# Group loop of a fused decoder layer: q, k/v and gate columns as paired blocks in token layout, weighted values in two f32r passes

## The chip, the cores and the metric

The kernel runs as one program on one core of one Trainium2 chip. The metric is the device time of one execution in microseconds (us). Before the change three executions take 1397.42 us in the median (1395.48 to 1399.1). The engines are PE (matrix products, with PEld for the loading of the stationary operand), DVE (vector work), ACT (scalar and activation work), POOL and SP. Each has its own instruction queue that runs strictly in order, and engines wait for each other by semaphores.

## The reference, cut to what matters

One decoder layer on 512 tokens of 1024 channels, in float32. A normalised input `h` is multiplied with one wide matrix `w_in`; its columns feed two mixers that run over the same four groups:

```
h = rms_norm(x);  q, k.., v.., g_nsa, z, xbc, dt, gate_a, gate_b = split(h @ w_in)
# A: attention, per group 4 heads of 64; per head three branches
s = (rms_norm(q) * k_gain...) @ rms_norm(k)^T - slope * distance      # causal
o = g0 * softmax(s_cmp) @ v_cmp + g1 * softmax(s_sel) @ v_sel + g2 * softmax(s_win) @ v_win
# B: Mamba-2, per group 8 heads of 64
xbc = silu(conv4(xbc));  y = ssd_chunked(x, dt, a, B, C) + d * x
y   = rms_norm(y * silu(z)) * norm_w
merged = sigmoid(gate_a) * (o @ w_proj_a) + sigmoid(gate_b) * (y @ w_proj_b)
x = x + merged @ w_out;   x = x + conv-GLU-FFN(rms_norm(x))
```

With 512 tokens the selected blocks are all blocks and the window covers all tokens, so both branches are plain causal attention over 512 keys.

## The kernel before, in words

**Products.** A float32 operand is split into a high and a low part of PE's reduced format f32r, and a product of two is three passes: high by high, low by high, high by low (L481, L482, L483 in `ktile`). A weight unit is 1024 rows by 128 columns. SP loads it, ACT writes its high part (`hi`, L852), DVE its low part (`lo`, L1236), and PE multiplies it with the transposed input `hT`: 8 steps k of 3 matmuls over all 512 tokens, the output being channels by tokens. This is one block, 24 matmuls. There are 3 slots for split units.

**Stages.** A pre-phase of 9 blocks; four groups of 14 blocks each (x 4, B, C, z 4, then q, q, k/v, k/v of the next group); 12 more blocks for the merge gates; merge, output product, FFN. A group does attention for its 4 heads and 2 branches, which makes 8 units n = 2r + br (head r, branch br), and then the SSD mixer.

**Inside a group.** Small work of PE is called between the steps k of a block by the dictionary `between`. In order:

- `to_tokens` transposes the four q and k/v blocks (tile `chan`) to token layout, ACT copies them to `tok`. DVE makes squares and the root, then `tokn` (L1382, written to piece_e). PE transposes that back (`backs`), and ACT and DVE make high and low parts (`qs`, `khh`, `kll`).
- `scores(n)` (L631), 8 matmuls; DVE adds the bias and takes the row maximum (`ttr`, L1411, piece_a); ACT takes the exponentials (`exps`, L1028, piece_b); DVE scales them (`scale`, L1449 to L1455).
- `p_transposes` (L474, t<-piece_b): four sets j = 0 to 3 of 4, 3, 2 and 1 transposes, into two banks in turn. ACT copies each set to `pT` (L1045, piece_d), and that copy sets the bank free (semaphore `t_rel`), for which set j+2 waits. Then the weighted values (L675): one plain float32 matmul for each j, recorded as two.
- Once a group `comp_scores` (L610, 32 matmuls), `comp_probs` on DVE (L1431 to L1442) and, for each pair of heads, the compressed values (L680).
- DVE's order in unit n: `scale(n)`, the next head's bias for odd n, `ttr(n+1)`, `lo`, `conv(n)` (L1345, L1348) for n < 6, `comp_probs` for n = 0.
- The x and z tiles are transposed to tokens (`xz_transposes`), ACT takes the Silu of x, B, C (L1057) and of z (L1065), and the SSD loop runs over 8 half chunks (L702, L722, L735, L745 on PE, L1484 to L1540 on DVE). `y_transposes` end the group.

No scheduler is at work: the order on each engine is the order of the calls in the code.

Of the kernel before, what the change touches and what calls it, by code (L numbers as in the profile page):

```python
# [43 lines left out]
SLOTS = 3  # L44
# [15 lines left out]
PRE_BLOCKS = 9  # L60
GROUP_BLOCKS = 14
GATE_BLOCKS = 2 * KD
U_GRP = B_GRP = PRE_BLOCKS
U_GAT = B_GAT = PRE_BLOCKS + G * GROUP_BLOCKS
U_MRG = B_MRG = U_GAT + GATE_BLOCKS - 4
# [4 lines left out]
BX, BB, BC, BZ, BF = 0, 4, 5, 6, 10  # L70
# [16 lines left out]
def program(nc, io, out, spill):  # L87
    with ExitStack() as ctx:
# [11 lines left out]
        whi = [sb(f"whi{s}", [P, 8, P], F32R) for s in range(SLOTS)]  # L100
        wlo = [sb(f"wlo{s}", [P, 8, P], F32R) for s in range(SLOTS)]
# [10 lines left out]
        chan = sb("chan", [P, 4, T], c=ph12)  # L112
        ph1 = ExitStack()
# [4 lines left out]
        cmask = sb("cmask", [P, T], c=ph1)  # L118
# [11 lines left out]
        vc_all = sb("vc_all", [NC, G, DH], c=ph1)  # L130
# [20 lines left out]
        tok = sb("tok", [P, 4, NT, P], c=ph1)  # L151
        sq = sb("sq", [P, NT, P], c=ph1)
        ss = sb("ss", [P, 4, 8], c=ph1)
# [5 lines left out]
        vcg = sb("vcg", [P, R, DH], c=ph1)  # L159
# [11 lines left out]
        obuf = [sb(f"obuf{i}", [P, T], c=ph1) for i in range(2)]  # L171
        xraw = [sb(f"xraw{i}", [P, T], c=ph1) for i in range(2)]
        xc = sb("xc", [P, 6, T], c=ph1)
        zchan = sb("zchan", [P, 4, T], c=ph1)
# [4 lines left out]
        piece_c = sb("piece_c", [P, R * T], c=ph1)  # L179
        piece_d = sb("piece_d", [P, 3 * T], c=ph1)  # L180
# [6 lines left out]
        full = [cols_e(6 + i) for i in range(2)]  # L187
# [4 lines left out]
        pT = piece_d[:, 0:WID]  # L192
        yoff = piece_d[:, :].rearrange("p (c t) -> p c t", c=3)
        sneg = [piece_a[:, WID * i:WID * (i + 1)] for i in range(2)]
        prob = [piece_b[:, WID * i:WID * (i + 1)] for i in range(2)]
        pcT = piece_c[:, 0:T]
        xdt = piece_a[:, 0:NT * T].rearrange("p (c t) -> p c t", c=NT)
        xdt2 = piece_b[:, 0:3 * T].rearrange("p (c t) -> p c t", c=3)
        Bt = piece_b[:, 3 * T:4 * T].rearrange("p (c n) -> p c n", c=NT)
        CBm = piece_b[:, 4 * T:5 * T].rearrange("p (c n) -> p c n", c=NT)  # L200
        zs = piece_c[:, :].rearrange("p (c t) -> p c t", c=NT)
        Xt = tok[:, :, :, :].rearrange("p c a n -> p c (a n)")
# [4 lines left out]
        sg = sb("sg", [P, GATE_BLOCKS, T], c=ph2)  # L207
# [38 lines left out]
        r_full, r_lo, kcs_hi = sem("r_full"), sem("r_lo"), sem("kcs_hi")  # L246
        tokn_ready, gcopy_ready = sem("tokn_ready"), sem("gcopy_ready")
# [3 lines left out]
        y_ready = sem("y_ready")  # L251
# [18 lines left out]
        TP, TG = 15, 64  # L270
        SG = 1 + 8 * 3 + 1
        K_TOK, K_BACK, K_CMP, K_XZ, K_BT, K_ST, K_YO, K_Y = 0, 4, 18, 44, 52, 54, 57, 60
        K_UNIT = [10, 14, 20, 24, 28, 32, 36, 40]
# [4 lines left out]
        x1T_banks = (s0, s1, s2, ob)  # L278

# [10 lines left out]
        def _(sp):  # L290
# [60 lines left out]
            def group_loads(g):  # L351
                for b in range(BF):
                    if b < BB:
                        col = g * 512 + (C_X + P * (b - BX))
                    elif b < BZ:
                        col = g * P + (C_B if b == BB else C_C)
                    else:
                        col = g * 512 + (C_Z + P * (b - BZ))
                    halves(g * GROUP_BLOCKS + (U_GRP + b), w_in_cols(col))

            for b in range(4):
                qkv(5 + b, 0, b)
            for g in range(G - 1):
                group_loads(g)
                for b in range(4):
                    qkv(g * GROUP_BLOCKS + (U_GRP + BF + b), g + 1, b)
            group_loads(G - 1)

            def gate_unit(s):
                halves(s + (U_GAT - 4), w_in_cols(s * P + C_GA))  # L370

            for s in range(7):
                gate_unit(s)
# [12 lines left out]
            for s in range(7, GATE_BLOCKS):  # L386
                gate_unit(s)
                if s < 12:
                    y_back(s - 6)
# [45 lines left out]
        def _(pool):  # L435
            seq = Count(pool, pool_seq)
            for tile in (ident[:, :], cmask[:, :], cmask_c[:, :, :]):
                seq.done(nc.gpsimd.memset(tile, 0.0))
            for tile in (tri_le[:, :], gt[:, :], anyvis[:, :]):
                seq.done(nc.gpsimd.memset(tile, 1.0))  # L440
            seq.fence()
# [8 lines left out]
            nc.gpsimd.affine_select(out=cmask[:, :], in_=cmask[:, :], compare_op=ALU.is_ge, fill=NEG, base=T - P,  # L450
                                    pattern=[[-1, T]], channel_multiplier=1).then_inc(const_ready, 1)
            nc.gpsimd.iota(negdist[:, :], [[1, T]], base=P - T, channel_multiplier=-1,
                           allow_small_or_imprecise_dtypes=True).then_inc(const_ready, 1)
# [7 lines left out]
        CONSTS = 9  # L461

        @block.tensor
        def _(pe):
# [20 lines left out]
            def gemm(B, par, units, movs, between=None):  # L485
# [34 lines left out]
            def pre_gemm(b):  # L520
                gemm(b, b % 2, [(b, 8)], hT)
# [8 lines left out]
            for b in range(2, 6):  # L530
                pre_gemm(b)
# [10 lines left out]
            pre_gemm(6)  # L542
# [21 lines left out]
            gemm(7, 1, [(7, 8)], hT, {0: hid_back, 4: second})  # L564
# [6 lines left out]
            pre_gemm(8)  # L571
# [5 lines left out]
            ins.then_inc(t_fill, 1)  # L577
# [266 lines left out]
        def _(act):  # L844
# [112 lines left out]
            for g in range(G):  # L957
# [78 lines left out]
                for n in range(8):  # L1036
                    if n == 4:
                        o_out(0)
# [666 lines left out]
```

## Time and profile before

| | us |
|---|---|
| median of three executions | 1397.42 (1395.48 to 1399.1) |
| the profiled execution | 1396.07 |
| its span | 1394.3 |
| pre-phase | 102.78 |
| four groups | 168.38, 166.36, 165.11, 166.37 |
| merge gates | 76.00 |
| merge, output, FFN | 549.0 |
| PE busy | 1336.0 (96% of the span) |
| DVE, ACT busy | 822.7 (59%), 593.8 (43%) |

The busy time of PE overlaps itself, since a matmul's record goes on while the next one has begun; how long a matmul costs is read from the start of one to the start of the next. A wait in the tables is the time before an instruction in which its engine had nothing to do, and behind the arrow stands what ended it. Shares of busy time are means over stages with different limits, so the groups are read by themselves.

### The profile page before, as it was taken

How to read it: one execution, taken by the hardware profiler on the slowest of the kernel's cores; microseconds unless marked ns; L12 is line 12 of the kernel's file. 1: busy time of each engine (PE TensorE's matmuls, PEld its weight loads, DVE VectorE, ACT ScalarE, POOL GpSimd, SP SyncE). 2: the span in 40 equal slices, each digit the busy share in tenths (PEclk: the TensorE clock that was granted, in tenths of full speed). 3: DMA queues.
4: the chain of work that ended last, by engine and by line, in shares of the span. 5: the costliest groups of instructions: out<-in, count | busy, mean ns of one | idle time of the engine just before them, and what ended most of it. 6: DMA issues, size and time to landing. Idle time of an engine off the chain costs nothing.

```text
span 1394.3 us, 16620 instructions
## 1 busy us (share of the span) xinstructions
PE 1336.0 (96%) x6341; PEld 1052.5 (75%) x6341; DVE 822.7 (59%) x1546; ACT 593.8 (43%) x1050; POOL 4.1 (0%) x19
## 2 busy tenths in 40 slices
PE   3998999999998999989999999999999999999999
PEld 2787777777786776767777788887878888888887
DVE  3417855778567774777747353333368887886222
ACT  5524565455654546464564542222342223322120
POOL 1000000000000000000000000000000000000000
PEclk9999999999999999999999999999999999999999
DMA  8311212212112112121121833332423333333231
GB/s 251 76 47 31 61 53 53 77 31 67 48 38 77 46 54 68 32 76 46 54 68 35 280 105 96 91 91 91 167 62 105 91 91 91 97 100 106 102 118 68
DMA packets 185587, 116.27 MB, mean 83 GB/s; under 512 B 25917, under 2 KB 169637, under 8 KB 185509
## 3 DMA queue, kind: packets, MB, share of 16 engines
q1 hardware_dynamic: 182053, 108.92, 26.8%
q10 hardware_dynamic: 3456, 6.29, 1.2%
q8 instruction: 51, 0.84, 0.2%
q14 instruction: 27, 0.22, 0.0%
HBM read 106.80 MB, written 8.39 MB: 83 GB/s over the span
## 4 chain that ended last, share of the span: by engine, by line
PE 82%; DVE 9%; ACT 5%; issue 2%; SPq 1%; DMA 0%; ACTq 0%; DVEq 0%
PE g L481 18%; PE g L482 17%; PE g L483 17%; PE ob L675 5%; PE t L474 5%; PE s L631 3%; PE s L783 2%; PE s L785 1%; PE s L784 1%; PE s L610 1%; PE t L538 1%; DVE piece_e L1523 1%; PE g L783 1%; PE t L783 1%; PE t L785 1%
## 5 line engine op out<-in xcount | busy, mean ns | idle before, releaser
L1236 DVE TENSOR_TENSOR wlo<-wraw,whi 128x1024 fp32r<-128x1024 f32 x175 | 213.7, 1222 | 201.6 <-ACT whi L852 201.2
L852 ACT ACTIVATE whi<-wraw 128x1024 fp32r<-128x1024 f32 x175 | 184.8, 1057 | 261.9 <-DMA wraw<-in_ffn_w_up 140.4
L481 PE MATMUL g<-hT_hi,whi 128*128 128x512 f32 x616 | 264.5, 429 | 4.1 <-DVE hT_lo L1243 3.4
L482 PE MATMUL g<-hT_lo,whi 128*128 128x512 f32 x616 | 245.8, 399 | 0.0
L483 PE MATMUL g<-hT_hi,wlo 128*128 128x512 f32 x616 | 245.6, 399 | 0.0
L481 PE MATMUL g<-h2T_hi,whi 128*128 128x512 f32 x352 | 139.8, 397 | 0.0
L481 PEld LDWEIGHTS g<-hT_hi,whi 128*128 128x128 f32 x616 | 117.7, 191 | 29.2 <-issue 5.9
L482 PE MATMUL g<-h2T_lo,whi 128*128 128x512 f32 x352 | 139.5, 396 | 0.0
L483 PE MATMUL g<-h2T_hi,wlo 128*128 128x512 f32 x352 | 139.5, 396 | 0.0
L483 PEld LDWEIGHTS g<-hT_hi,wlo 128*128 128x128 f32 x616 | 117.1, 190 | 28.4
L482 PEld LDWEIGHTS g<-hT_lo,whi 128*128 128x128 f32 x616 | 118.0, 192 | 21.3 <-issue 1.9
L1045 ACT ACTIVATE piece_d<-t 128x512 f32<-128x512 f32 (+3 forms) x128 | 48.9, 434 | 121.3 <-PE t L474 120.7
L481 PEld LDWEIGHTS g<-h2T_hi,whi 128*128 128x128 f32 x352 | 66.3, 188 | 16.4 <-issue 0.2
L483 PEld LDWEIGHTS g<-h2T_hi,wlo 128*128 128x128 f32 x352 | 66.3, 188 | 16.2
L482 PEld LDWEIGHTS g<-h2T_lo,whi 128*128 128x128 f32 x352 | 66.3, 188 | 15.9
L483 PE MATMUL g<-yT_hi,wlo 128*128 128x512 f32 x192 | 76.1, 396 | 0.0
L481 PE MATMUL g<-yT_hi,whi 128*128 128x512 f32 x192 | 76.1, 396 | 0.0
L482 PE MATMUL g<-yT_lo,whi 128*128 128x512 f32 x192 | 76.1, 396 | 0.0
L675 PE MATMUL ob<-piece_d,tok 128*64 128x512 f32 (+3 forms) x256 | 75.8, 439 | 0.0
L1028 ACT ACTIVATE piece_b<-piece_a,negmx 128x512 f32<-128x512 f32 (+3 forms) x128 | 70.1, 554 | 1.7 <-DVE negmx L1411 1.6
L675 PEld LDWEIGHTS ob<-piece_d,tok 128*64 128x64 f32 x256 | 32.4, 136 | 46.4 <-issue 36.8
L1411 DVE CUSTOM_DVE_ANT_0 piece_a<-s,hbias 128x512 f32<-128x512 f32 (+3 forms) x128 | 55.1, 487 | 4.1 <-PE s L631 3.5
(293 smaller groups left out, 2069.9 us busy)
## 6 DMA issues: line engine op xcount, KB each, us to landing
wraw<-in_w_in SPq DMA_DIRECT2D x152, 256.0 KB, 3.2
wraw<-in_ffn_w_up SPq DMA_DIRECT2D x88, 256.0 KB, 3.2
wraw<-in_ffn_w_down SPq DMA_DIRECT2D x44, 256.0 KB, 3.2
wraw<-in_w_proj_b SPq DMA_DIRECT2D x32, 256.0 KB, 3.3
yT_lo<-spill SPq DMA_DIRECT2D x6, 1024.0 KB, 7.9
spill<-zchan ACTq DMA_DIRECT2D x16, 256.0 KB, 2.3
wraw<-in_w_proj_a SPq DMA_DIRECT2D x16, 256.0 KB, 3.3
wraw<-in_w_out SPq DMA_DIRECT2D x16, 256.0 KB, 3.5
```

What stands on the lines that cost most here:

```text
L474: last = nc.tensor.transpose(dst, src, ident[0:n, 0:n])
L481: nc.tensor.matmul(gb[par][:, :], w, hi, start=k == 0, stop=False)
L482: nc.tensor.matmul(gb[par][:, :], w, lo, start=False, stop=False)
L483: return nc.tensor.matmul(gb[par][:, :], wl, hi, start=False, stop=last)
L631: ins = nc.tensor.matmul(bk[:, o:o + w], qs[r][:, P * i:P * (i + 1)], k[:, 0:w], start=k is khh[br], stop=k is kll[br])
L675: ins = nc.tensor.matmul(orow[:, P * j:T], tok[:, 2 + br, j, DH:P], pT[:, offT[j]:offT[j] + w], start=br == 0 and j == 0, stop=False)
L783: nc.tensor.matmul(banks[i][:, :], hi, w[:, kk, :], start=start, stop=False)
L852: nc.scalar.activation(whi[u % SLOTS][:, :, :], wraw[u % 2][:, :, :], ACT.Copy).then_inc(w_hi, 1)
L1028: nc.scalar.activation(prob[n % 2][:, o:o + w], sneg[n % 2][:, o:o + w], ACT.Exp, scale=-1.0, bias=negmx[n % 2][:, i:i + 1], accum_out=rsu ...
L1045: nc.scalar.activation(pT[:, offT[j]:offT[j] + w], tb[par][:, 0:w], ACT.Copy).then_inc(t_rel, 1)
L1236: V.tensor_tensor(wlo[u % SLOTS][:, :, :], wraw[u % 2][:, :, :], whi[u % SLOTS][:, :, :].bitcast(F32), ALU.subtract).then_inc(w_lo, 1)
L1411: ins_ = V.tensor_tensor_reduce(sneg[n % 2][:, off[i]:off[i] + w], bk[:, o:o + w], hbias[r % 2][:, P * (3 - i):T], -1.0, 3e38, ALU.add, AL ...
```

## The change

Seven things are changed together.

1. The group loop is rotated: the pre-phase has 13 blocks and does the four x blocks of group 0 as well; a group's 14 blocks are B, C, z 4, then q, q, k/v, k/v and the x 4 of the next group (merge gates in the last). The gate stage has 8 blocks left.
2. z, q and k/v are computed in pairs of units with the operands swapped: `hT` is stationary and both units' columns move, 256 at a time, so the output stands in tokens by channels. A pair is two halves of 48 matmuls. `to_tokens` and the z part of `xz_transposes` are dropped.
3. The weighted values take two f32r passes: `pT` is split into a high part (ACT, as before) and a low part (`p_low` on DVE), and the values stand as 64 high and 64 low columns side by side (`vst`). The two halves of the output are added by `out_half` on ACT and `out_fold` on DVE, once per head. The compressed values go the same way for each head (`cmp_low`, `vcg`). The bank of a transposed set is set free by `p_low`, not by ACT's copy.
4. Weighted values of unit n-1 stand inside block n, after its first step.
5. ACT makes the bias (`head_bias`) and the first tap of the convolution (`evac_x`), which DVE made.
6. `head_lo` on DVE reads the bank itself and sets it free; ACT writes one tile there and not two.
7. Squares, root and the convolutions of x move to the group before, the constants of the next group too. There are 4 slots.

```diff
+            def half_pair(u, h, between=None):
+                pe.wait_ge(g_rel, u - 1)
+                first = u - h
+                pe.wait_ge(w_lo, first + 2)
+                sl = slot_of(first)
+                for t in range(2):
+                    cols = slice(P * (2 * h + t), P * (2 * h + t + 1))
+                    out_ = gb[u % 2][:, 256 * t:256 * (t + 1)].rearrange("p (a n) -> p a n", a=2)
+                    for k in range(KD):
+                        ...
+                        w, wl = w_high[:, sl:sl + 2, k, :], w_low[:, sl:sl + 2, k, :]
+                        nc.tensor.matmul(out_, hT[0][:, k, cols], w, start=k == 0, stop=False)
+                        nc.tensor.matmul(out_, hT[0][:, k, cols], wl, start=False, stop=False)
+                        ins = nc.tensor.matmul(out_, hT[1][:, k, cols], w, start=False, stop=k == KD - 1)
+                ins.then_inc(mm_done, 1)
...
+                def weighted_values(n):
+                    r, br = n // 2, n % 2
+                    if n == 0:
+                        pe.wait_ge(v_lo, g * 2 + 2)
+                    if br == 0:
+                        pe.wait_ge(o_fold, g * R + r)
+                    for j in range(NT):
+                        pe.wait_ge(t_rel, g * TG + (TP + K_UNIT[n] + j + 1))
+                        w = P * (NT - j)
+                        for part in pT:
+                            ins = nc.tensor.matmul(ob[:, P * j:T], vst[:, br, j, :, :].rearrange("p a d -> p (a d)"),
+                                                   part[:, offT[j]:offT[j] + w],
+                                                   start=br == 0 and j == 0 and part is pT[0], stop=False)
...
-                    between = {at[0]: lambda: p_transposes((0, 1)), at[1]: lambda: p_transposes((2, 3))}
                     if n == 0:
-                        between = {1: lambda: backs((5,)), 6: comp_scores, 7: lambda: scores(1)}
+                        between[0] = comp_scores
+                        between[3] = lambda: scores(1)
+                    else:
+                        between[1] = lambda: weighted_values(n - 1)
...
+                def p_low(n):
+                    for j in range(NT):
+                        dve.wait_ge(pT_hi, g * 32 + (4 * n + j + 1))
+                        w = P * (NT - j)
+                        V.tensor_tensor(pT[1][:, offT[j]:offT[j] + w], tb[(TP + K_UNIT[n] + j) % 2][:, 0:w],
+                                        pT[0][:, offT[j]:offT[j] + w].bitcast(F32), ALU.subtract).then_inc(t_rel, 1)
...
+                for n in range(8):
+                    scale(n)
+                    if n < 7:
+                        ttr(n + 1)
+                    if n in (2, 4, 6):
+                        out_fold(n // 2 - 1)
+                    lo(u0 + 4 + n)
+                    if n < 2:
+                        conv(g, 4 + n)
+                    if n == 0:
+                        comp_probs()
+                    if n == 2 and g < G - 1:
+                        key_consts(g + 1)
+                    if n == 7:
+                        am(0)
+                        am(1)
+                        if g < G - 1:
+                            dve.wait_ge(g_rel, u0 + OQ + 2)
+                            qk_squares(0)
+                            qk_squares(1)
+                    p_low(n)
...
                 lo(u0 + 12)
+                if g < G - 1:
+                    conv(g + 1, 0)
+                    dve.wait_ge(g_rel, u0 + OQ + 4)
+                    qk_squares(2)
+                    qk_squares(3)
+                    qk_root()
```

On DVE, in unit n = 0 of a group, from the ends of `ttr(1)` to the scaling of unit 1 (L1449 before, L1564 after), before:

```order
614 L1411 ISA piece_a,negmx<-s,hbias 128x128
615 L1411 ISA negmx 128x1
616 L1236 TENSOR_TENSOR wlo<-wraw,whi 128x1024 [waits w_hi]
617 L1345 TENSOR_SCALAR xc<-xraw,pcol 128x512 [waits g_rel]
618 L1348 SCALAR_TENSOR_TENSOR xc<-xraw,pcol,xc 128x511 [waits dve_seq]
619 L1348 SCALAR_TENSOR_TENSOR xc<-xraw,pcol,xc 128x510 [waits dve_seq]
620 L1348 SCALAR_TENSOR_TENSOR xc<-xraw,pcol,xc 128x509 [waits dve_seq]
621 L1431 TENSOR_REDUCE cstat<-cs 128x16 [waits c_exp]
622 L1433 RECIPROCAL cstat<-cstat 128x16 [waits dve_seq]
```

and after, `comp_probs` being L1546 to L1557:

```order
689 L1319 TENSOR_TENSOR w_low<-wraw,w_high 128x1024 [waits w_hi]
690 L1364 SCALAR_TENSOR_TENSOR xbc<-xraw,pcol,xbc 128x511 [waits g_rel]
691 L1364 SCALAR_TENSOR_TENSOR xbc<-xraw,pcol,xbc 128x510 [waits dve_seq]
692 L1364 SCALAR_TENSOR_TENSOR xbc<-xraw,pcol,xbc 128x509 [waits dve_seq]
693 L1546 TENSOR_REDUCE cstat<-cs 128x16 [waits c_exp]
694 L1548 RECIPROCAL cstat<-cstat 128x16 [waits dve_seq]
695 L1550 TENSOR_TENSOR cstat<-cstat,anyvis 128x16 [waits dve_seq]
696 L1554 TENSOR_TENSOR cstat<-cstat,gates 128x16 [waits dve_seq]
697 L1557 TENSOR_TENSOR cs<-cs,cstat 128x16x31 [waits dve_seq]
698 L1580 TENSOR_TENSOR pT_lo<-t,pT_hi 128x512 [waits pT_hi_done]
699 L1580 TENSOR_TENSOR pT_lo<-t,pT_hi 128x384 [waits pT_hi_done]
```

Behind the convolution and `comp_probs` now stand the four instructions (two shown) that set PE's transpose banks free; before nothing of PE hung on this place. On DVE in unit n = 7, after its scaling, now (`sq` and `ss` are the squares of the next group's q blocks):

```order
831 L1319 TENSOR_TENSOR w_low<-wraw,w_high 128x1024 [waits w_hi]
832 L1608 TENSOR_TENSOR piece_e<-strict_gt,adt 128x512 x2
833 L1373 TENSOR_TENSOR sq<-chan 128x512 [waits g_rel]
834 L1375 TENSOR_REDUCE ss<-sq 128x8 [waits dve_seq]
835 L1373 TENSOR_TENSOR sq<-chan 128x512 [waits dve_seq]
836 L1375 TENSOR_REDUCE ss<-sq 128x8 [waits dve_seq]
837 L1580 TENSOR_TENSOR pT_lo<-t,pT_hi 128x512 [waits pT_hi_done,dve_seq]
838 L1580 TENSOR_TENSOR pT_lo<-t,pT_hi 128x384 [waits pT_hi_done]
```

The squares stood at the head of the group before and are now ahead of the release in the last unit. On PE, the weighted values of a unit and its neighbours, before at a block's end:

```order
1082 L483 MATMUL g<-hT_hi,wlo 128x512
1083 L675 MATMUL ob<-piece_d,tok 64x512 [waits t_rel]
1084 L675 MATMUL ob<-piece_d,tok 64x384 [waits t_rel]
1085 L675 MATMUL ob<-piece_d,tok 64x256 [waits t_rel]
1086 L675 MATMUL ob<-piece_d,tok 64x128 [waits t_rel]
1087 L680 MATMUL ob<-piece_c,vcg 128x512 [waits t_rel]
```

and after, within the next block's half:

```order
1604 L547 MATMUL g<-w_high,hT_lo 128x256
1605 L686 MATMUL ob<-pT_hi,vst 128x512 [waits t_rel]
1606 L686 MATMUL ob<-pT_lo,vst 128x512
1607 L686 MATMUL ob<-pT_hi,vst 128x384 [waits t_rel]
1608 L686 MATMUL ob<-pT_lo,vst 128x384
1609 L686 MATMUL ob<-pT_hi,vst 128x256 [waits t_rel]
1610 L686 MATMUL ob<-pT_lo,vst 128x256
1611 L686 MATMUL ob<-pT_hi,vst 128x128 [waits t_rel]
1612 L686 MATMUL ob<-pT_lo,vst 128x128
1613 L693 MATMUL ob<-pcT_hi,vcg 128x512 [waits t_rel,vcg_ready]
1614 L693 MATMUL ob<-pcT_lo,vcg 128x512
1615 L545 MATMUL g<-w_high,hT_hi 128x256
```

Each plain matmul has become a pair, and the whole stands a step into the following block.

## Rows read from the trace of the kernel before

**Rows 1.** The page: busy time of each engine.
```profile
PE 1336.0 (96%) x6341; PEld 1052.5 (75%) x6341; DVE 822.7 (59%) x1546; ACT 593.8 (43%) x1050; POOL 4.1 (0%) x19
```

**Rows 2.** Windows by stage, second group: length, busy PE, PEld, DVE, ACT, POOL; PEclk, DMA.
```profile
271.16:437.52 166.36, 159.25 (x827) 121.96 (x826) 114.28 (x264) 89.93 (x188) 0.00 (x0) 0.98 0.20 54
```

**Rows 3.** Waits of PE, second group: us in total, times, longest.
```profile
PE t L474 <- DVE piece_e L1382: 1.2, 1, 1.2
PE t L474 <- ACT khh L1005: 1.0, 1, 1.0
```

**Rows 4.** Timeline of PE, end of unit 5, scores of unit 7: start, us, instruction.
```profile
360.74 2.37 PE L675 MATMUL ob<-piece_d,tok 128*64 128x512 f32 x8
363.03 0.50 PE L631 MATMUL s<-khh,qs 128*128 128x512 f32 x1
...
363.96 0.28 PE L631 MATMUL s<-khh,qs 128*128 128x256 f32 x1
364.08 0.28 PE L631 MATMUL s<-kll,qs 128*128 128x256 f32 x1
...
364.37 0.45 PE L481 MATMUL g<-hT_hi,whi 128*128 128x512 f32 x1
```

**Rows 5.** Timeline of PE, one set of to_tokens in the third group.
```profile
438.30 0.60 PE L474 MATMUL t<-ident,chan 128*128 128x128 f32 x4
438.65 0.48 PE L481 MATMUL g<-hT_hi,whi 128*128 128x512 f32 x1
438.97 0.40 PE L482 MATMUL g<-hT_lo,whi 128*128 128x512 f32 x1
439.20 0.40 PE L483 MATMUL g<-hT_hi,wlo 128*128 128x512 f32 x1
```

**Rows 6.** Timeline of DVE, unit 0 of the second group.
```profile
302.37 0.17 DVE L1449 RECIPROCAL pscale<-rsum 128x4 f32<-128x4 f32 x1
...
305.61 1.22 DVE L1236 TENSOR_TENSOR wlo<-wraw,whi 128x1024 fp32r<-128x1024 f32 x1
...
307.32 2.32 DVE L1348 SCALAR_TENSOR_TENSOR xc<-xraw,pcol,xc 128x511 f32<-128x511 f32 x3
309.56 0.66 DVE L1431 TENSOR_REDUCE cstat<-cs 128x16 f32<-128x496 f32 x1
...
311.56 0.17 DVE L1449 RECIPROCAL pscale<-rsum 128x4 f32<-128x4 f32 x1
```

**Rows 7.** Timeline, units 5 to 7 of the second group: ACT, and two sets on PE.
```profile
359.78 0.72 ACT L1028 ACTIVATE piece_b<-piece_a,negmx 128x512 f32<-128x512 f32 x1
...
361.96 0.58 ACT L992 ACTIVATE zchan<-g 128x512 f32<-128x512 f32 x1
...
363.50 1.28 ACT L1057 ACT_TABLE_LOAD   x1
364.80 2.78 ACT L1057 ACTIVATE xc<-xc 128x3072 f32<-128x3072 f32 x1
...
377.11 0.93 PE L474 MATMUL t<-ident,piece_b 128*128 128x128 f32 x7
377.75 0.98 ACT L1045 ACTIVATE piece_d<-t 128x512 f32<-128x512 f32 x2 [2.37 <-PE t L474]
```

**Rows 8.** Timeline of DVE and PE, opening of the first group.
```profile
109.19 0.68 DVE L1373 TENSOR_TENSOR sq<-tok 128x512 f32<-128x512 f32 x1
...
113.90 0.18 DVE L1213 TENSOR_SCALAR newton<-ss 128x32 f32<-128x32 f32 x1
...
116.58 3.70 DVE L1382 TENSOR_TENSOR piece_e<-tok,rstd 128x512 f32<-128x512 f32 x6
117.33 1.97 PE L474 MATMUL t<-ident,piece_e 128*128 128x128 f32 x8 [4.46 <-DVE piece_e L1382]
```

**Rows 9.** Timeline of PE and DVE, SSD loop of the second group.
```profile
405.86 1.00 PE L735 MATMUL ob<-piece_a,piece_e 128*128 128x64 f32 x8
408.54 0.69 DVE L1523 TENSOR_TENSOR piece_e<-piece_e,piece_b 128x512 f32<-128x512 f32 x1 [3.89 <-ACT piece_e L1077]
```

More of the change, by code:

```diff
@@ L43 @@
 FB = F // P
-SLOTS = 3
+SLOTS = 4
 EPS = 1e-6
@@ L69, with slot_of, done_for_slot @@
 UNITS = U_DN + FB
-BX, BB, BC, BZ, BF = 0, 4, 5, 6, 10
+OB, OC, OZ, OQ, OX = 0, 1, 2, 6, 10
+X0_UNITS = (7, 10, 11, 12)
+PAIRS = {5, 8} | {U_GRP + GROUP_BLOCKS * g + o for g in range(G) for o in ((2, 4, 6, 8) if g < G - 1 else (2, 4))}
+def slot_of(u):
+    return (u if u < PRE_BLOCKS else u + 1) % SLOTS
+def done_for_slot(u):
+    before = [v for v in range(u) if slot_of(v) == slot_of(u)]
+    if not before:
+        return 0
+    return before[-1] + (2 if before[-1] in PAIRS else 1)
 class Count:
@@ L129, in program @@
         kcs = sb("kcs", [P, 2, G, 32], F32R, ph1)
-        vc_all = sb("vc_all", [NC, G, DH], c=ph1)
+        vc_all = sb("vc_all", [NC, G, 2, DH], F32R, ph1)
+        sq = sb("sq", [P, NT, P], c=ph1)
+        ss = sb("ss", [P, 4, 8], c=ph1)
+        rstd_qk = sb("rstd_qk", [P, 32], c=ph1)
+        xraw = [sb(f"xraw{i}", [P, T], c=ph1) for i in range(2)]
         pre = ExitStack()
@@ L385, in _ @@
             y_back(0)
-            for s in range(7, GATE_BLOCKS):
+            for s in range(EARLY_GATES + 3, GATE_BLOCKS):
                 gate_unit(s)
-                if s < 12:
-                    y_back(s - 6)
+                y_back(s - EARLY_GATES - 2)
             for m in range(KD):
@@ L529, in _ @@
             transposes(9, 1, [(tb[1][:, P * i:P * (i + 1)], small[:, P * i:P * (i + 1)]) for i in range(NT)])
-            for b in range(2, 6):
-                pre_gemm(b)
+            for b in range(2, 5):
+                block_of(b)
+            half_pair(5, 0)
+            half_pair(6, 1)
             pe.wait_ge(pe_added, 4)
@@ L582, in T_ @@
                     return g * TG + (TP + k), (TP + k) % 2
[L584 to L593 removed]
+                u0 = U_GRP + GROUP_BLOCKS * g
                 def backs(es):
@@ L694, in _ @@
+                    transposes(tau, par, [(tb[par][:, P * b:P * (b + 1)], xcx[:, b, P * c:P * (c + 1)])
+                                          for b in range(4)])
+                block_of(u0 + OX, {1: lambda: weighted_values(7), 4: lambda: xz_transposes(0), 5: lambda: xz_transposes(1),
                               6: lambda: xz_transposes(2), 7: lambda: xz_transposes(3)})
@@ L761, in _ @@
             yb_ = [y[:, 8:24, :] for y in yT]
-            for b in range(GATE_BLOCKS - 4):
-                gemm(B_GAT + b, (B_GAT + b) % 2, [(U_GAT + b, 8)], hT)
+            for b in range(GATE_BLOCKS - EARLY_GATES):
+                block_of(U_GAT + b)
             pe.wait_ge(yT_lo, 6)
@@ L988, in evac_z, with evac_gate @@
-                def evac_z(b):
-                    src = took(b)
-                    if b == BZ:
-                        act.wait_ge(z_stored, g * 64 + 64)
-                    nc.scalar.activation(zchan[:, b - BZ, :], src[:, :], ACT.Copy).then_inc(g_rel, 1)
-                    hi_after(b)
-                for b in range(4):
-                    evac_tok(b)
-                evac_x(BX)
+                def evac_gate(u, dst):
+                    act.wait_ge(mm_done, u + 1)
+                    nc.scalar.activation(dst, gb[u % 2][:, :], ACT.Copy).then_inc(g_rel, 1)
+                    hi(u + 3)
@@ L1036, in _ @@
                 for n in range(8):
-                    if n == 4:
+                    if n in (2, 4, 6):
+                        out_half(n // 2 - 1)
+                    if n == 5:
                         o_out(0)
+                    if n % 2 == 0 and 0 < n < 6:
+                        head_bias(n // 2 + 1)
                     for j in range(NT):
@@ L1416, in _ @@
                 ttr(0)
-                head_lo(5)
+                for br in range(2):
+                    dve.wait_ge(v_hi, g * 2 + (br + 1))
+                    V.tensor_tensor(vst[:, br, :, 1, :], tokq[:, 2 + br, :, DH:P], vst[:, br, :, 0, :].bitcast(F32),
+                                    ALU.subtract).then_inc(v_lo, 1)
                 dve.wait_ge(s_fill, g * SG + 4)
```

578 lines of the change are left out of this document (315 added, 263 removed).

## The prediction, made before the changed kernel was timed

> **What bounds the kernel now.** I read the page's first part, then the windows by stage, PE's waits in one middle group, and the timelines of PE, DVE and ACT there. PE is busy nearly all of the span [rows 1], and in the second group it is at work for all but a few of 166.36 us at a granted clock of 0.98, while DVE is busy for 114.28 and ACT for 89.93 [rows 2]. So work taken off PE in a group is worth its full length, unless PE then waits. The waits of before are short and at known places [rows 3]. What matters is what PE waits for inside a unit: a set of p transposes needs its bank back from the set two before it. Today ACT gives it back by one copy, and ACT starts that copy 0.64 us after the sets begin [rows 7]. The changed kernel lets DVE give it back, and DVE works through its queue in order. So the forecast has two parts: PE's saving, and the places where DVE comes to `p_low` late.
>
> **PE's saving, per group.** A set of four transposes takes 0.35 us (438.30 to 438.65), and the step after it starts 0.32 instead of 0.23 later [rows 5]: 0.44 us. Eight sets go (q and k/v, z): 3.5 us. The weighted values of a unit take 2.29 us (360.74 to 363.03) [rows 4]. Instead there are two passes over 1280 columns, at 0.12 us per 256 columns (363.96 to 364.08 [rows 4]) 1.2 us, with the start 1.25: 1.04 saved, 8 units, 8.3 us. The compressed values cost 0.3 more (four times two passes of 0.23 against two plain products of some 0.8). Sum: 11.5 us a group, 46 for four.
>
> The halves of a pair have 48 matmuls of 256 columns. At 0.12 each that is 5.6 us, as long as a block of 24 at 0.23 [rows 4, 5]. The bounds are the rows of `scores`: 0.112 to 0.122 gives 0.24 us either way for a half, 32 halves, 8 us. I take 5.6. The four x blocks that move into the pre-phase, 22 us, leave the gate stage again; both are PE at work, so that is nothing. SP's loads of the weights keep number and size, in a new order and with one slot more of lead, and ACT still spills six tiles a group; no wait of PE in the group ends on a load now.
>
> **DVE's price.** `p_low` is four subtractions of 512 to 128 columns. No row shows one that takes this form from a transpose bank; a 512 wide one from SBUF takes 0.68 [rows 8], so I take 0.7 for the first, 0.5 for the second, 1.7 for all, with 1.0 and 2.2 as ends (half a microsecond either way at each late place). Eight units make 14 us of DVE a group, and ACT takes some 6 back (bias, first tap). DVE has room for that as a sum. Not as an order: what stands ahead of `p_low` in each unit decides. I follow each middle group, with these durations: scaling and `ttr` together 3.24 (302.37 to 305.61), `lo` 1.2, three taps 2.24, `comp_probs` 2.0 [rows 6]; exponentials 2.2 (359.78 to 361.96), two bank copies 0.98, table load 1.28, Silu 2.78 [rows 7]; all squares 4.7, of which the two wide ones 3.0, and root 2.7 [rows 8]; on PE a step k 0.7 and scores 1.34 [rows 4, 5].
>
> - Unit 0. From the end of scores(1), DVE needs 0.4 for the rest of `ttr`, then `lo` 1.2, taps 2.24, `comp_probs` 2.0, the first subtraction 0.7: 6.5. PE is there after two steps, sets 0 and 1 (0.6) and two steps: 3.4. It waits 3.1, and 0.4 more for the second bank; 0.5 of this was there before. **+3.0**.
> - Unit 1. Counted from the start of set 2 of unit 0: ACT's last two copies and the exponentials end at 3.6, scaling and `ttr` at 6.9, `lo` 8.1, taps 10.3, first subtraction 11.0. PE: one step, scores, a step, weighted values, four steps, sets, a step, in all 8.6. **+2.4**.
> - Unit 2. Two copies more on ACT ahead of the exponentials (5.1), then 3.24, `out_fold` 0.65, `lo` 1.2, the next group's constants 1.3, subtraction 0.7: 12.2; PE 10.0 to 10.6. **+1.8**.
> - Units 3 to 5. `p_low` can start when ACT has copied, some 1.2 after the sets, and the second bank is free 2.5 after them, while PE does sets and three steps, 2.7 to 3.0. **Nothing**, with 0.2 to 0.5 of slack.
> - Unit 6. ACT does the Silu of x, B and C (4.1 with its table) and `out_half` ahead of the copies, and DVE's `out_fold` waits for `out_half`, with `lo` and `p_low` behind it: 12.4 against PE's 10.0. **+2.4**.
> - Unit 7. Table load and exponentials to 4.9, scaling 1.6, `lo` 1.2, two masks 1.3, squares 3.0, subtraction 0.7: 12.7; PE has no more scores and needs 9.1. **+3.6**.
> - SSD loop. Three taps, two narrow squares (1.7) and the root, 6.6 us, now stand between the last `lo` and the loop. Before, DVE waited 3.89 us at 408.54, 2.7 us after PE entered the loop at 405.86 [rows 9], so 3.9 of the 6.6 is covered. From 408.54 on DVE has no more gaps in the loop, so the rest ends it later. **+2.8**.
> - Opening. The backs' banks are now given back by DVE behind `lo` and taps, about 2.5 of wait for the 2.2 there are now [rows 3]; `comp_scores` waits for `ttr(0)` behind taps. **+1.1**.
>
> That is 17.1 us of new waits against 11.5 saved: **+5.6** for a middle group.
>
> Group 0 has the opening worse still. Before, PE waited 4.46 us there for `tokn` [rows 8]. Now DVE's queue after the last pre-phase block is: that block's taps (2.24, behind 1.2 of ACT), barrier and clears 1.4, constants and values 2.3, the first `tokn` 0.6 (3.70 for six [rows 8]), 7.9, less a step: 7.3 on top of the backs' waits, where before it was 1.7 more than in a middle group. +5.6 more: **+11.2**. The last group has no next one: no constants, squares or root, taps only for B and C. Its waits are 1.1 + 3.0 + 2.4 + 0.5 + 2.4 + 0.7 and it saves 2.2 at the loop and the end: 7.9 against 11.5, **-3.6**.
>
> Sum: 11.2 + 5.6 + 5.6 - 3.6 = 18.8. The profiled execution took 1396.07 (span 1394.3 and 1.8 around it), 1.35 under the median of its runs, so 1415 us.
>
> **The rivals.**
>
> *PE stays the bound.* If ACT and DVE keep up, all 46 us arrive: 1350. For it: DVE and ACT are at work for two thirds or less of a group [rows 2]. Against: both work in order, and each late place above is a chain, not a sum. The Trainium skill (Perfetto Trace Analysis, Identifying the Most-Contended Engine) says to improve the engine with the highest occupancy first, and for PE to go by the share of its weight loads. By it PE is the engine to relieve, and 1350 would be the time. This trace agrees on the engine (PEld 75%, DVE 59%).
>
> *Half the waits come.* DVE's early items may lie in time that I count twice, since a PE that waits in unit 0 gives DVE time for unit 1. With half of the new waits, a middle group is 2.9 shorter, the last 7.5, and group 0 2.7 longer: 1386. With three quarters the sum is near nothing.
>
> *Long waits cost clock.* After the 32 narrow matmuls of `comp_scores` the granted clock falls to the lower level, 1.2 GHz, for some microseconds; PEclk of 0.98 in a group [rows 2] is 3 us of that. If the waits of 3 us and more in units 0 and 7 and at the loop do the same, each adds some 2 us: 6 in each of four groups, 1439. For it: behind the wait of 4.46 us in group 0 two sets took 1.97 us, where one takes 0.60 [rows 5, 8]. Against: the waits forecast here are shorter than that, and the short ones of before [rows 3] left the clock at 0.98.
>
> *Loads are not hidden.* With 256 columns there are twice as many loads of the stationary operand. If each were paid in full, a half would take some 10 us and the kernel 1550. Against: in `scores` 256 column matmuls follow each other by 0.12 us, each with its own load [rows 4]. The Trainium skill (TensorE: Matmul & The Clock Gate, The mechanism) says that a load overlaps with running matmuls only when the row groups differ, which here they never do; by that the halves would cost the 1550. The trace differs, and the measurement decides.
>
> **How the numbers follow.** Forecast (1402 to 1430) 0.48. Half the waits, or up to three quarters: 1376 to 1393, 0.19; PE the bound 0.05; loads 0.01; clock 0.12; the remaining 0.15 between 1393 and 1401. What a measurement of this kernel can tell from no change is 0.3%, 4.2 us. So faster 0.24, same 0.15, slower 0.61. The range 1376 to 1434 takes in the half cases and leaves out the far ends.
>
> **What would show it.** In the changed profile: PE waits at the transposes of piece_b for DVE's pT_lo, of 2 to 4 us in units 0, 1, 2, 6 and 7 and none in 3 to 5; the first group some 179 us, the middle ones 171 to 172, the last 163; matmuls of 256 columns 0.12 apart; weighted values 1.25. PE's own length per unit shows the saving right or wrong, the waits per place the other side. The forecast is wrong if PE's waits for pT_lo sum to under 10 us a group, or if DVE waits for ACT in these units with nothing behind it late.

## The result and the profile after

The changed kernel takes 1411.01 us in the median of four executions (1410.1 to 1411.81), the kernel before 1397.71 beside it: ratio 1.0096, interval 1.0079 to 1.0114. It is slower by 13 us; 1415 was forecast. The profiled execution took 1411.07 us.

The page after, against [rows 1]: PE is busy for 27 us less, DVE for 48 more.

```profile
PE 1308.8 (93%) x6997; PEld 1104.7 (78%) x6997; DVE 870.2 (62%) x1667; ACT 600.3 (43%) x1047; POOL 3.7 (0%) x18
```

The windows after by stage, in the columns of [rows 2]: pre-phase, then the four groups.

```profile
0.00:126.06 126.06, 102.25 (x558) 88.38 (x558) 50.32 (x111) 56.82 (x87) 3.68 (x18) 1.00 0.42 120
126.06:300.00 173.94, 151.17 (x989) 134.11 (x990) 132.37 (x316) 90.90 (x187) 0.00 (x0) 0.95 0.18 48
300.00:470.44 170.44, 152.40 (x989) 135.36 (x988) 126.42 (x295) 90.75 (x188) 0.00 (x0) 0.95 0.20 54
470.44:640.64 170.20, 151.76 (x989) 134.53 (x988) 126.55 (x295) 91.38 (x188) 0.00 (x0) 0.96 0.20 53
640.64:804.06 163.42, 150.53 (x894) 129.27 (x892) 110.64 (x254) 89.19 (x185) 0.00 (x0) 0.96 0.20 58
```

Two columns answer the question. The second group is 4.1 us longer than the one in [rows 2], though PE is busy for 7 us less in it. And PEclk is 0.95, where it was 0.98. Since the clock has two levels, 1.2 and 2.4 GHz, a mean of 0.95 over 170.44 us means that a tenth of it ran at half speed, and half of that, 0.05 of the stretch or 8.5 us, is the most that this can cost; before it was 0.02 of 166.36, 3.3 us. The last digit is worth 0.9 us either way. Slow time in which PE only waits costs nothing. Some of it fell so, in a wait of the first group and in one of the second (the same columns; PE busy for 0.00 us at a PEclk of 0.50):

```profile
129.60:133.97 4.37, 0.00 (x0) 0.00 (x0) 3.84 (x14) 1.33 (x2) 0.00 (x0) 0.50 0.00 0
334.40:336.07 1.67, 0.00 (x0) 0.03 (x1) 1.60 (x5) 0.00 (x0) 0.00 (x0) 0.50 0.00 0
```

Half of these times comes off the cost: the slow clock took 7.7 us in the second group, 4.3 more than before, and some 6.5 in the first, 3 more.

PE's waits in that second group, in the columns of [rows 3]:

```profile
PE t L505 <- DVE pT_lo L1580: 9.9, 5, 3.6
PE s L790 <- DVE piece_e L1681: 2.5, 4, 0.8
PE t L505 <- DVEq L1501: 2.0, 1, 2.0
PE s L655 <- DVE negmx L1523: 1.2, 1, 1.2
PE t L505 <- ACT zs L1183: 1.1, 1, 1.1
PE t L777 <- ACT piece_e L1168: 1.0, 1, 1.0
PE ob L790 <- DVE piece_e L1681: 0.3, 1, 0.3
```

They sum to 18.0 us, against 6.9 before, where these stood beside the two of [rows 3], and three of 0.4 or less:

```profile
PE t L474 <- ACT piece_c L1105: 1.7, 1, 1.7
PE t L474 <- ACT piece_c L1065: 1.0, 1, 1.0
PE s L735 <- DVE piece_e L1523: 0.9, 2, 0.6
```

The first line after, 9.9 us in five places, is new: PE's p transposes wait for `p_low`. The books of this middle group are so: waits +11.1, slow clock +4.3, length +4.1, so PE's own work is 11.3 shorter. That last figure is what is left over, not a reading.

### The profile page after: what moved, and what is told of

The parts are those of the page before. It is cut to its first block, busy times and chain, and to the rows that moved or that the text cites. A ratio compares the mean times of both kernels' runs of the same rounds, so it can differ in the third digit from the quotient of the medians.

```text
span 1409.3 us, 18064 instructions
## 1 busy us (share of the span) xinstructions
PE 1308.8 (93%) x6997; PEld 1104.7 (78%) x6997; DVE 870.2 (62%) x1667; ACT 600.3 (43%) x1047; POOL 3.7 (0%) x18
## 4 chain that ended last, share of the span: by engine, by line
PE 66%; DVE 20%; ACT 9%; issue 3%; SPq 1%; ACTq 0%; DMA 0%; DVEq 0%
PE g L512 12%; PE g L514 12%; PE g L513 12%; PE t L505 3%; PE g L545 3%; PE g L547 3%; PE g L546 3%; DVE w_low L1319 2%; DVE xcx L1364 2%; PE s L671 2%; ACT piece_b L1104 2%; PE s L838 2%; PE s L840 1%; PE s L839 1%; PE ob L686 1%
## 5 line engine op out<-in xcount | busy, mean ns | idle before, releaser
L907 ACT ACTIVATE w_high<-wraw 128x1024 fp32r<-128x1024 f32 x175 | 185.0, 1058 | 304.5 <-DMA wraw<-in_ffn_w_up 143.4
L1319 DVE TENSOR_TENSOR w_low<-wraw,w_high 128x1024 fp32r<-128x1024 f32 x175 | 213.1, 1220 | 114.8 <-ACT w_high L907 108.2
L512 PE MATMUL g<-hT_hi,w_high 128*128 128x512 f32 x360 | 154.9, 430 | 5.1 <-DVE hT_lo L1326 4.1
L545 PE MATMUL g<-w_high,hT_hi 128*128 128x256 f32 x512 | 156.5, 306 | 0.0
L547 PE MATMUL g<-w_high,hT_lo 128*128 128x256 f32 x512 | 148.4, 290 | 0.0
L546 PE MATMUL g<-w_low,hT_hi 128*128 128x256 f32 x512 | 148.1, 289 | 0.0
L514 PE MATMUL g<-hT_hi,w_low 128*128 128x512 f32 x360 | 145.4, 404 | 0.0
L513 PE MATMUL g<-hT_lo,w_high 128*128 128x512 f32 x360 | 145.3, 404 | 0.0
L512 PE MATMUL g<-h2T_hi,w_high 128*128 128x512 f32 x352 | 139.8, 397 | 0.0
L514 PE MATMUL g<-h2T_hi,w_low 128*128 128x512 f32 x352 | 139.5, 396 | 0.0
```

The lines of the kernel that those rows point to most:

```text
L512: nc.tensor.matmul(gb[par][:, :], w, hi, start=k == 0, stop=False)
L513: nc.tensor.matmul(gb[par][:, :], w, lo, start=False, stop=False)
L514: return nc.tensor.matmul(gb[par][:, :], wl, hi, start=False, stop=last)
L545: nc.tensor.matmul(out_, hT[0][:, k, cols], w, start=k == 0, stop=False)
L546: nc.tensor.matmul(out_, hT[0][:, k, cols], wl, start=False, stop=False)
L547: ins = nc.tensor.matmul(out_, hT[1][:, k, cols], w, start=False, stop=k == KD - 1)
```

## The experiments

Each kernel was timed beside the kernel before.

| kernel | us | ratio to before, interval |
|---|---|---|
| changed | 1411.01 | 1.0096, 1.0079 to 1.0114 |
| e1, p_low first | 1370.87 | 0.9821, 0.9799 to 0.9842 |
| e2, root early | 1409.22 | 1.0091, 1.0075 to 1.0107 |
| e3, opening of group 0 | 1415.59 | 1.0134, 1.0116 to 1.0153 |
| e4, no low part | 1355.96 | 0.9713, 0.9697 to 0.973 |
| e5, DVE at both ends | 1373.32 | 0.9829, 0.9814 to 0.9844 |
| e6, ACT's Silu moved | 1365.29 | 0.9774, 0.975 to 0.9798 |
| e7, kernel before with a wait | 1415.92 | 1.0136, 1.0119 to 1.0153 |
| e8, e6 with the old opening | 1362.82 | 0.975, 0.9737 to 0.9763 |
| e9, e8 with taps in a wait | 1354.45 | 0.97, 0.9681 to 0.9719 |

**e1: p_low first.**

```diff
                     lo(u0 + 4 + n)
-                    if n < 2:
-                        conv(g, 4 + n)
+                    p_low(n)
                     if n == 0:
                         comp_probs()
-                    if n == 2 and g < G - 1:
-                        key_consts(g + 1)
-                    if n == 7:
-                        ...
-                    p_low(n)
+                    if n in (3, 4):
+                        conv(g, 1 + n)
+                    if n == 5 and g < G - 1:
+                        key_consts(g + 1)
+                am(0)
+                am(1)
+                ...
```

> The changed kernel with DVE's order altered in the units alone: p_low stands right behind lo in every unit; the taps of B and C go to units 3 and 4, the next group's constants to unit 5, comp_probs, the masks and the two wide squares stand behind p_low. Theory (the order of DVE's queue makes PE wait, and the long waits cost clock): the waits for pT_lo fall from 9.9 us in a middle group to about 4 (unit 6, where ACT's Silu is the cause, keeps 2), the granted clock of a group rises from 0.95 to 0.97, each group gets 8 to 10 us shorter, the time is 1370 to 1380. Rival (DVE has too much to do, and what is put off is late elsewhere): the waits come back in units 3 to 5 and at the loop, the time is 1403 to 1413.

It took 1370.87 us. Only the order of DVE's calls differs. In its second group the window and PE's first waits read:

```profile
288.55:448.73 160.18, 150.38 (x990) 134.27 (x988) 126.31 (x295) 90.65 (x188) 0.00 (x0) 0.96 0.21 57
```

```profile
PE t L505 <- DVE pT_lo L1580: 2.4, 2, 2.0
PE s L790 <- DVE piece_e L1680: 2.2, 2, 1.7
...
PE s L655 <- DVE negmx L1523: 1.1, 1, 1.1
```

The wait for pT_lo fell from 9.9 to 2.4 us, and the group from 170.44 to 160.18, with DVE as busy as before (126.31 to 126.42): it was the place and not the amount. The slow clock gave back 2 us at most (0.04 for 0.05 of the group), less than expected: a new slow stretch, at 421.7 to 428.4, stands in the middle of the SSD loop. It comes behind a wait of 1.7 us, where the loop's longest was 0.8 in the changed kernel. So the rival, that what is put off comes late elsewhere, is refuted for the sum and for units 3 to 5, but in the loop a part did come late.

**e2: root early.**

```diff
+                if g < G - 1:
+                    dve.wait_ge(g_rel, u0 + OQ + 4)
+                    qk_squares(2)
+                    qk_squares(3)
+                    qk_root()
                 out_fold(3)
...
                     conv(g + 1, 0)
-                    dve.wait_ge(g_rel, u0 + OQ + 4)
-                    qk_squares(2)
-                    qk_squares(3)
-                    qk_root()
```

> The changed kernel with one stretch of DVE moved: the narrow squares and the root of the next group stand ahead of out_fold(3), where DVE waits some 6 us for ACT, and not between lo and the SSD loop. Theory: PE's waits in the loop (2.5 us in a middle group) go down to about 1, first three groups alone: 5 to 8 us less, 1403 to 1406. Rival (DVE was not late for the loop; PE waits there for the half chunks' own work): no change, 1410 to 1412.

1409.22 lies between the theory's range and the rival's, nearer to the rival's, but not by its reason. The waits in the loop did fall, in the third group from 2.6 to 1.4 us, and the opening's rose. The window of the third group, which lost most (the first was 1.8 us shorter than in the changed kernel, the second 1.2 longer, the last equal):

```profile
468.72:642.43 173.71, 155.86 (x990) 138.69 (x988) 126.50 (x294) 91.17 (x188) 0.00 (x0) 0.93 0.20 52
```

and of PE's waits in it:

```profile
PE t L505 <- DVEq L1501: 3.4, 2, 2.3
PE s L655 <- DVE negmx L1523: 1.5, 1, 1.5
PE s L790 <- DVE piece_e L1682: 1.1, 2, 0.6
```

Some 1.4 us were taken back in the opening (3.4 for 2.3 at the backs, 1.5 for 1.2 ahead of `comp_scores`), and PEclk is 0.93 for 0.96, up to 5 us of the group. What the loop gained, the next wait and the clock took.

**e3: opening of group 0.**

```diff
-            conv(0, 2)
             qk_root()
-            conv(0, 3)
...
-                if g:
-                    conv(g, 2)
+                conv(g, 2)
...
-                if g:
-                    conv(g, 3)
+                conv(g, 3)
```

> The changed kernel with the opening of group 0 made like that of the other groups: the taps of x blocks 2 and 3 stand behind the first head_lo, not in the pre-phase ahead of the first tokn. Theory: of the wait of 7.0 us for tokn in group 0, 4.5 go, and 1 to 2 of slow clock with it: 1405 to 1407. Rival (the wait is barrier and constants): within 1 us of 1411.

1415.59, 4.6 more: outside the theory's range and the rival's. PE's wait for `tokn` in group 0 went from 7.0 to 4.9 us, and one of 1.0 for the backs' bank and one of 1.5 ahead of `comp_scores` came up behind it:

```profile
PE t L505 <- DVE piece_e L1481: 4.9, 1, 4.9
...
PE s L655 <- DVE negmx L1519: 1.5, 1, 1.5
...
PE t L505 <- DVEq L1499: 1.0, 1, 1.0
```

Of the 4.5 us that were to go, 2.1 went. That the rest is barrier and constants, as the rival had it, fits e5, where the constants move too and the wait falls to 1.9. The loss is in the groups: the first was 2.6 us longer, the second 3.1, at 173.50 and a PEclk of 0.94, and the third 3.1, though from the second on the instructions are the changed kernel's, word for word. Their slow stretches fell elsewhere and lasted longer. The four executions of e3 go from 1411.78 us at a mean granted clock of 0.977 to 1417.67 at 0.972, so a part of it differs from one execution to the next; what sets that was not tried.

**e4: no low part.**

```diff
-                        for part in pT:
+                        for part, fresh in ((pT[0], True), (pT[0], False)):
...
-                    p_low(n)
```

and ACT's copy counts up `t_rel`. So the kernel leaves out the low part of the probabilities and takes the high part twice.

> The changed kernel without the low part of the probabilities: both f32r passes of the weighted values use the high part, p_low is left out on DVE, and ACT's copy sets the bank free, as in the kernel before. PE's instructions stay the same in number and size. Theory (the price of the change is p_low and its place in DVE's order): the waits for pT_lo go, 10 us a group, slow clock of 3 to 5 us with them, and each group takes 156 to 160; the time is 1355 to 1365. Rival (PE's saving did not come in full, the halves or the two passes cost more than forecast): the waits go, but the time stays above 1385.

1355.96, as the theory had it. A middle group:

```profile
284.71:441.59 156.88, 149.41 (x989) 134.34 (x988) 112.72 (x263) 90.59 (x188) 0.00 (x0) 0.96 0.22 59
```

There is no wait for pT_lo left in it, and five others stay (7.3 us). Of the slow clock some 2 us went and not 3 to 5 (0.04 of the group for 0.05). The PE instructions number as many as in the changed kernel, so PE's saving is there in full; its price was `p_low` and what followed from it, 55 us in all.

**e7: the kernel before with a wait.** The disputed thing was what a wait of 3 us costs. Six copies on ACT hold up the first bank copy of unit 7:

```diff
+                        if n == 7 and j == 0:
+                            for i in range(6):
+                                nc.scalar.activation(junk[:, :], negdist[:, :], ACT.Copy).then_inc(held, 1)
+                                act.wait_ge(held, 6 * g + i + 1)
```

> The kernel before the change with six idle copies on ACT ahead of the first bank copy of unit 7, each waiting for the one before it, so that PE waits some 3.3 us there, once in each group; nothing else is altered. Theory (a wait of 3 us also costs clock): a slow stretch of 3 to 4 us of work follows it in each group, 1.5 to 2.5 us lost, and the time grows by 18 to 24 us, to 1415 to 1421. Rival (a wait costs its own length): 13 us more, 1409 to 1411, with no slow stretch behind it.

1415.92, in the theory's range: 19.4 us more for four waits of 3.0, 12 us. On PE, second group, a matmul of 512 columns follows the one before by 0.23 us ahead of the wait (382.91 to 383.14) and by 0.42 behind it (387.25 to 387.67):

```profile
382.91 0.39 PE L483 MATMUL g<-hT_lo,whi 128*128 128x512 f32 x1
383.14 0.40 PE L484 MATMUL g<-hT_hi,wlo 128*128 128x512 f32 x1
386.56 0.62 PE L475 MATMUL t<-ident,piece_b 128*128 128x128 f32 x3 [3.02 <-ACT piece_d L1050]
...
387.25 0.62 PE L483 MATMUL g<-hT_lo,whi 128*128 128x512 f32 x1
387.67 0.63 PE L484 MATMUL g<-hT_hi,wlo 128*128 128x512 f32 x1
```

```profile
275.27:447.83 172.56, 162.68 (x828) 123.59 (x826) 114.35 (x264) 93.80 (x194) 0.00 (x0) 0.96 0.20 53
```

The group is 6.2 us longer than in [rows 2], and PEclk fell from 0.98 to 0.96, which is 3.5 of them. Only one of the two new slow stretches stands behind the wait, from 387.2 to 390.7. The other follows the end of the SSD loop, where PEclk was 1.00 before:

```profile
431.70:435.00 3.30, 3.30 (x10) 2.53 (x9) 3.20 (x6) 0.72 (x2) 0.00 (x0) 0.50 0.42 108
```

So the price, half as much again and more for a wait of 3 us, is shown as a sum over the kernel; in this group half of the clock's part is paid at the wait and half elsewhere.

**e5, e6, e8, e9: towards a kernel that beats both.** All have e1's order of the units. e5 moves squares and root ahead of `out_fold(3)` and orders the opening anew; e6 keeps that opening, moves ACT's two Silu and puts the narrow squares and the root behind `out_fold(3)` again; e8 goes back to the old opening, but for the constants of group 0; e9 alters two things in it.

```diff
# e6, ACT
+                    if n == 7:
+                        act.wait_ge(conv_done, g * 6 + 6)
+                        ... Silu of xcx, xbc
                     evac_mid(n)
-                    if n == 5:
-                        ...
+                    if n == 6:
+                        ... Silu of zs
# e9, DVE
-                lo(u0 + 1)
...
-                for e in range(3):
-                    head_lo(e)
+                head_lo(0)
+                head_lo(1)
+                lo(u0 + 1)
+                head_lo(2)
...
-                conv(g, 3)
                 ttr(0)
                 ...
+                conv(g, 3)
                 dve.wait_ge(s_fill, g * SG + 4)
```

> The kernel with p_low first, and DVE's order altered at the group's two ends too: all squares and the root ahead of out_fold(3); the opening with the taps of x block 2 behind the first four head_lo, those of block 3 in the wait for comp_scores, those of the next group's block 1 behind the scaling of y; in group 0 the constants behind the first scores and not ahead of tokn. Theory: against the kernel with p_low first, PE's wait of 7.0 us in group 0 falls to some 3, the opening's waits of 3.1 us in the others to 1 to 2, the loop's from 2.2 to 1.5, and one or two slow stretches a group go: 10 to 18 us less, 1353 to 1361. Rival (DVE is the bound at the group's ends, so what one place gains the next one gives back, as when the root alone was moved): 1366 to 1371.

e5 took 1373.32, 2.5 us more than e1 and above the theory's range and the rival's. In group 0 the wait for `tokn` fell to 1.9 us and one of 4.0 for `kcg` came ahead of `comp_scores`; in the others that place went from e1's 1.1 to 2.6:

```profile
PE s L655 <- DVE negmx L1512: 2.6, 1, 2.6
```

> The kernel before it, and ACT's two Silu moved: that of z behind the last exponentials, that of x, B and C behind the bank copies of unit 7; two table loads a group less; the root behind the taps ahead of the loop. Theory: the wait of 2.0 us for pT_lo in unit 6 goes, unit 7 gets one of some 0.8, the SSD part starts earlier by 1 to 3 us: 4 to 10 us less than the kernel without this, 1346 to 1354. Rival (the tail is bound by DVE, not by ACT): within 3 us of it.

e6 took 1365.29, 8 less than e5 as expected, though not the number. What the Silu and what the move of squares and root gave was not tried apart. The wait of 2.0 for pT_lo in unit 6 is gone:

```profile
PE t L505 <- DVE pT_lo L1577: 0.6, 2, 0.5
```

> The kernel with p_low first, ACT's two Silu moved and the root behind the taps ahead of the loop, but the opening of the groups as in the changed kernel; in group 0 the constants stand behind the first scores, with the copy of kcg alone ahead of tokn. Theory (the new opening made ttr(0) later and cost PE 1.5 us more ahead of comp_scores, and group 0 waited 4 us there for kcg): the waits ahead of comp_scores go back to 1.1, group 0 gains 3 to 5 us: 1357 to 1363. Rival (the ends of a group are bound by DVE and what is moved there is given back): 1364 to 1368.

e8 took 1362.82, on the theory's side of the line but barely; e6's four executions reach from 1361.64 to 1368.57, so the 2.5 us between the two are hardly clear of the noise. The first group is 1.2 us shorter than e6's (161.93 for 163.14), not 3 to 5; its wait for `kcg` is gone. Ahead of `comp_scores` 1.5 us are left for the 1.1 expected, and the backs' bank now takes 3.0 (e6: 2.2): a part was given back.

```profile
PE t L505 <- DVEq L1500: 3.0, 2, 2.0
...
PE s L655 <- DVE negmx L1520: 1.5, 1, 1.5
```

> The kernel before it, and in the opening lo of the second block behind two head_lo, and the taps of x block 3 in DVE's wait for comp_scores; the taps of the next group's block 1 stay where the changed kernel has them. Theory: the wait of 2.0 us for the backs' bank falls to some 0.9, that ahead of comp_scores to under 0.3, and the slow stretch of 1.5 us in the opening goes: 2 to 4 us a group, 1347 to 1355. Rival (given back at the next place): within 3 us of the kernel before it.

e9 took 1354.45, 8 less than e8 and in the theory's range, but only in part by its reason. The wait ahead of `comp_scores` is gone; that for the backs' bank, expected at 0.9, is 3.6 us in two places:

```profile
PE t L505 <- DVEq L1498: 3.6, 2, 2.0
```

```profile
283.57:437.84 154.27, 145.07 (x990) 129.15 (x989) 125.94 (x294) 87.71 (x186) 0.00 (x0) 1.00 0.22 59
```

PE's waits there are nearly as long in sum (9.0 us) as those of e1 (9.8); most of what e9 has over it is the clock, 1.00 in this group and 0.98 in the next for 0.96. Why the slow stretches went was not tried. It beats the kernel before by 3.0% and the changed one by 57 us.

## Why the prediction was right

**PE's saving** was forecast at 11.5 us a group and came to 11.3 by the books above. A half's matmuls of 256 columns stand 0.12 apart, and a unit's weighted values took 1.21 us (363.36 to 364.57) where 1.25 was forecast:

```profile
363.36 0.39 PE L686 MATMUL ob<-pT_hi,vst 128*128 128x512 f32 x1
...
364.57 0.33 PE L545 MATMUL g<-w_high,hT_hi 128*128 128x256 f32 x1
364.74 0.28 PE L546 MATMUL g<-w_low,hT_hi 128*128 128x256 f32 x1
364.86 0.28 PE L547 MATMUL g<-w_high,hT_lo 128*128 128x256 f32 x1
```

The rival of loads that are not hidden is refuted by the same rows.

**The waits in the units** came where they were forecast, in the second group in units 0, 1, 2, 6 and 7 and nowhere in 3 to 5. Unit 0 of the second group, DVE and PE (start, us):

```profile
329.88 1.22 DVE L1319 TENSOR_TENSOR w_low<-wraw,w_high 128x1024 fp32r<-128x1024 f32 x1
331.02 2.31 DVE L1364 SCALAR_TENSOR_TENSOR xbc<-xraw,pcol,xbc 128x511 f32<-128x511 f32 x3
333.25 0.66 DVE L1546 TENSOR_REDUCE cstat<-cs 128x16 f32<-128x496 f32 x1
...
335.24 1.15 DVE L1580 TENSOR_TENSOR pT_lo<-t,pT_hi 128x512 fp32r<-128x512 f32 x2
```

```profile
336.07 0.87 PE L505 MATMUL t<-ident,piece_b 128*128 128x128 f32 x3 [3.55 <-DVE pT_lo L1580]
...
336.96 0.41 PE L546 MATMUL g<-w_low,hT_hi 128*128 128x256 f32 x1
337.17 0.41 PE L547 MATMUL g<-w_high,hT_lo 128*128 128x256 f32 x1
...
347.71 0.70 PE L505 MATMUL t<-ident,piece_b 128*128 128x128 f32 x3 [0.46 <-DVE pT_lo L1580]
```

The chain is the forecast's, term by term: `lo`, taps, `comp_probs`, and the first two subtractions 1.15 for 1.2; 3.55 us of wait where 3.5 was worked out. Unit 7 waited 3.1 for 3.6, unit 6 2.0 for 2.4. The loop's came to 2.8 in all (1.9 more) for 2.8 more.

**The step that was mis-sized** is the sum of 17.1 us of new waits: it came to 11.1. Units 1 and 2 were forecast at +2.4 and +1.8 and came to 0.5 and 0.8. And **the rival of the clock**, put at 0.12 as a case of its own, is the other part of the result, 4.3 us in the second group and 5.2 in the third. The two belong together. The last rows show it: behind the wait in unit 0 a matmul of 256 columns follows the other by 0.21 us and not 0.12, so PE loses time there, DVE gains it, and the next wait, at 347.71, is shorter. In the third group the clock held behind the same wait, unit 1 waited 1.65 us, and unit 2 not at all:

```profile
506.81 0.70 PE L505 MATMUL t<-ident,piece_b 128*128 128x128 f32 x3 [3.56 <-DVE pT_lo L1580]
...
507.47 0.28 PE L546 MATMUL g<-w_low,hT_hi 128*128 128x256 f32 x1
507.59 0.28 PE L547 MATMUL g<-w_high,hT_lo 128*128 128x256 f32 x1
...
517.48 0.70 PE L505 MATMUL t<-ident,piece_b 128*128 128x128 f32 x3 [1.65 <-DVE pT_lo L1580]
```

PE's way from the one wait to the next was put at 8.6 us. It took 11.2 in the second group (347.71 less 336.07 and the wait of 0.46) and 9.0 in the third (517.48 less 506.81 and 1.65): the forecast worked at full clock, and this is what that left out. By its own mark (wrong under 10 us of waits for pT_lo in a group) it fell just short in the second group, with 9.9; the third had 10.3. That the sum came out within 4 us of the measured time is in part luck, since one error filled the place of the other; e7 shows that the clock's price is real, e1 that most of the waits were the order.

**By groups**: the middle ones came to +4.1 and +5.1 (forecast +5.6), the last to -2.9 (-3.6), the first to +5.6 (+11.2). In the first the wait for `tokn` was 7.0 (7.3), but it came in place of the waits for the backs' bank and ahead of `comp_scores` (3.2 in the second group) and not on top of them. (The working of that wait has two slips: its terms sum to 7.7 and not 7.9, and the first group's wait before was 2.3 above a middle one's, 4.46 less 2.2, and not 1.7; together 0.8 us.) All its waits grew by 13.5 (23.0 for 9.5) and not by 22.7, and the clock's 3 filled a part of the gap. Over the four groups the waits are 42 us longer (72.3 for 30.4), where 65 were forecast, the slow clock costs some 16 more, where nothing was, and the length is 11.8 more, so that PE's own work is 46 shorter, as forecast. With the waits as they are and no more slow clock than before, the profiled execution would have stood at 1395, as before the change (some waits would have been longer then, as that of unit 1 in the third group). So that the kernel came out slower rests on the rival of the clock as much as on the sum. The stages outside the groups took 3.2 us more together (23.3 more in the pre-phase, 20.1 less behind the groups), where nothing was forecast. In e1 and e2, with the same instructions there, they took 727.5 and 727.6 us, for 728.1 before (its last stage is 549.3 us, 1394.3 less 845.0) and 731.3 here, so this is not the change's.

**The other rivals.** That half the waits come was nearly so (11.1 of 17.1), but the clock filled it. (Its upper end was also too low: by the forecast's own terms three quarters of the waits give 3.9 us more, 1400, and not 1393.) That PE stays the bound, 1350, is the time of the same PE work once DVE's order no longer holds it: e4 came to 1356, e9 to 1354. The rule of the Trainium skill (Perfetto Trace Analysis, Identifying the Most-Contended Engine), to optimise the engine of the highest occupancy first, named PE. The trace agrees on the engine (PEld 78%, DVE 62% after the change), but the gain came only with DVE's order changed: 1411 us as made, 1354 in e9.

## What to carry to other kernels

When a bank or buffer is to be set free by another engine, look up what stands ahead of that instruction in the engine's queue in every place of the loop: a subtraction of 0.7 us cost PE up to 3.6 in a middle group, and moving it ahead of work that is needed only later gave 40 us. Busy shares did not tell this (DVE 62%), the order listing did. And price a wait of PE of 3 us with the clock too: in e7 four of them, 12 us, cost 19.4.

## What the runs showed of the hardware that was not expected

The slow stretches are not bound to one place or one wait. In the changed kernel the granted clock fell to 0.50 at the wait of 3.55 us in unit 0 of the second group and not at that of 3.56 in the third, where the next wait, of 1.65, had a slow stretch behind it. With the same instructions in a group the granted clock was 0.95 in the changed kernel's second group and 0.94 in e3's, 3 us apart, and in e1 a slow stretch stands in the SSD loop, where the changed kernel has none. A wait of 1 to 2 us removed could be paid back in full this way (e2, e3), or come back several times over (e9's second group against e8's: 3.9 us shorter with 0.9 less of waits, PEclk 1.00 for 0.98). What sets it stays open.
